# Modulation of the first norm in four parts of two blocks, used at once by the first gate and up tiles; the recurrence's output norm at other fills

## Chip, cores and metric

The kernel runs on one core of a Trainium2 chip. The metric is the device time of one execution in microseconds (us): the median of the runs of the kernel before is 2604.66 us.

## What is computed

The reference runs a first block of two layers and then a second block of one layer over 512 tokens of width 1024. What matters here is its beginning:

```
c_act = silu(c)
mod = c_act @ ada_w[0] + ada_b[0]            # 1024 x 9216
sh1, sc1, g1, ... = split(mod, 9)
h = rms_norm(x, ln_ffn1) * (1 + sc1) + sh1
x = x + 0.5 * g1 * ((silu(h @ wg) * (h @ wu)) @ wd)
```

and, late in the program, the recurrence of the second block (HGRN): gates f, keys, queries and values from h, a chunked scan over heads, `o * rsqrt(mean(o*o) + eps) * out_norm * silu(g)`, and a projection. The output is compared in float32. Each product of large matrices is made of three float32r matmuls: high times high, high times low, low times high.

## The kernel before, in words

Everything lies transposed in on-chip memory: x, h_hi and h_lo are eight blocks of 128 features by 512 tokens. A weight tile is 1024 x 256 (1 MB). It arrives in `w_raw` (two slots), ACT rounds it to `w_hi_t` (`conv`, L981, two halves), POOL subtracts to get `w_lo_t` (L809, two halves), and PE uses it for two output blocks of 128 rows. An up op of the feed-forward part takes gate tiles (slot 0, banks 0 and 1) and up tiles (slot 1, banks 2 and 3) by turns; `i` counts such pairs. ACT takes the Silu of the gate banks (L1142), DVE multiplies (L1607), ACT rounds (L1145) and DVE subtracts (L1611).

**The opening** makes the 16 columns-of-128 of shift and scale (8 each, "m blocks") that the first norm needs. They are c_act times the first 2048 columns of `ada_w[0]`, 8 MB of weights. Blocks 0 and 1 come through PE from `ada_pe` (1 MB, 16 calls with one moving column, L2085). Blocks 2 to 7 come through DVE: `row_a` multiplies eight rows-of-128 of 768 columns by a column of `cact` and adds them up (L1473, L1476). Blocks 8 to 15 are `row_b`, eight times 1024 columns. A sum over partitions by PE follows (`first_sums`, L2064, one moving column each). x arrives behind `ada_pe` and the first quarter of `ada_a`; ACT squares it (L1065), PE transposes it (L2093), ACT copies it to x (L1061), PE sums the squares (L2099), ACT makes the inverse root in bank 6 (L1094, L1097). When all 16 blocks are there, `ada_fin` makes `mod` and `gain` (L1453, L1443); then per block of h: `start_scaled` on DVE (L1521), h_hi on ACT (L1101), `start_low` on DVE (L1527), and `start_units` on PE (L1895 to L1897), which does the whole first gate tile as the blocks of h come. The first up tile follows by `unit` (L1912, L1913, L1917).

The order of every engine's work is written out by hand. SP's queue issues the loads in program order, with waits between. DVE runs `ada_step`s between its other work: 20 in the first up op, 5 ahead of the multiplies of each `i` (L1427, L1430, 128 x 1024); they make the later modulation out of `ada_raw`, four slots, so that SP's issue of step s waits for step s-4.

**The recurrence** follows `hgrn_sequence()`: a list of steps that each engine reads for its own part. A `fill` is half of a 128-row block of the input projection on PE; steps put in with `after(k, step)` follow k fills later. `lev` steps (j, s) are the levels of the scan: DVE's `update` (L1265, L1281, L1282, L1286) feeds PE's products (L1837, L1843), and `keep` (L1295, L1303) stores the level before. `prep` scales gates and keys (L1318, L1319), `rest` steps subtract weights on DVE (L1311), `hn` is the output norm (L1333, L1335), `lo` its low part (L1341, L1342).

Of the kernel before, what the change touches and what calls it, by code (L numbers as in the profile page):

```python
# [8 lines left out]
F32 = mybir.dt.float32  # L9
# [5 lines left out]
P = 128  # L15
# [273 lines left out]
def hgrn_sequence():  # L289
# [37 lines left out]
    for j in range(4):  # L327
# [10 lines left out]
        for slot in range(12):  # L338
# [28 lines left out]
def build_program(nc, ins, out):  # L367
    ops, T = make_plan()
    with ExitStack() as ctx:
# [54 lines left out]
        ada_pe = w_raw[:, 1]  # L424
        ada_a = scr[:, 0:6144].rearrange("p (k n) -> p k n", k=KB)
        ada_a_acc = hidden[:, 2304:3072]
        ada_b = [scr[:, c:c + 2048].rearrange("p (k n) -> p k n", k=2) for c in (6144, 0, 2048, 8192)]
        ada_b_acc = hidden[:, 3072:4096]
# [3 lines left out]
        H_BANK = (ps[4], ps[5], ps[2])  # L432
# [48 lines left out]
        ada_pe_in = sem("ada_pe_in")  # L481
        c_in = sem("c_in")
        x_init = sem("x_init")
        ada_a_in = [sem(f"ada_a_in{i}") for i in range(4)]
        ada_b_in = [sem(f"ada_b_in{i}") for i in range(4)]
        pat_in = sem("pat_in")
        ada_dv_ok = sem("ada_dv_ok")
        ada_pe_ok = sem("ada_pe_ok")
# [159 lines left out]
        def _(sp):  # L648
# [42 lines left out]
            def first_a(q):  # L691

                sp.dma_start(ada_a[:, 2 * q:2 * q + 2, :], first_w[:, 2 * q:2 * q + 2, TW:4 * TW]).then_inc(ada_a_in[q], 16)

            def first_b(q):

                sp.dma_start(ada_b[q], first_w[:, 2 * q:2 * q + 2, D:2 * D]).then_inc(ada_b_in[q], 16)
# [6 lines left out]
            for q in range(1, 4):  # L704
                first_a(q)
            first_b(0)
            sp.wait_ge(ada_dv_ok, 3)
            first_b(1)
            small_rows(0, 9)
            sp.wait_ge(ada_dv_ok, 6)  # L710
            first_b(2)
            small_rows(9, len(rows))
            sp.wait_ge(init_p, 9)
            sp.wait_ge(sq_done, 4)
            first_b(3)
            weight(0, 0, tile_src("ffn1_wg", 0, 0, KB)[:, :, 0:TW], skip_wait=True)
            sp.wait_ge(ada_pe_ok, 1)
            weight(1, 1, tile_src("ffn1_wu", 0, 0, KB)[:, :, 0:TW], skip_wait=True)
# [3 lines left out]
            for op in ops:  # L722
                if op.kind == "up":
# [11 lines left out]
                    for i in range(op.nb // 2):  # L735
# [4 lines left out]
                        for s in steps[:RING - 1]:  # L740
# [3 lines left out]
                        for s in steps[RING - 1:]:  # L744
# [228 lines left out]
        def _(act):  # L973
# [97 lines left out]
            for op in ops:  # L1071
                nxt = op.t0 + 2
                if op.kind in ("norm", "final"):
# [18 lines left out]
                    if late is None:  # L1092
                        act.wait_ge(ssum_mm, 2)
                        act.activation(ps[6][:], ps[6][:], ACT.Ln, bias=eps, scale=1.0 / D).then_inc(ln_ok, 1)  # L1094
                        lns[0] += 1
                        act.wait_ge(ln_ok, lns[0])
                        act.activation(ps[6][:], ps[6][:], ACT.Exp, scale=-0.5).then_inc(root_ok, 2)  # L1097
                        conv(0, 0)
                        for kb in range(DB):
                            act.wait_ge(h_t, op.h0 + 2 * kb + 2)  # L1100
                            act.activation(blk(h_hi, kb), H_BANK[kb % 3][:], ACT.Identity, bias=shift_col(op, kb))\  # L1101
                               .then_inc(h_hi_s, 2)
                            if kb == 2:
                                conv_half(1, 1, 0)
                            elif kb == 4:
                                conv_half(1, 1, 1)
                        act.wait_ge(init_d, 2)
                        act.activation(small[:, 6:8], small[:, 6:8], ACT.Exp).then_inc(init_a, 1)
# [1168 lines left out]
```

## Time and profile before

| | |
|---|---|
| runs, median (lowest to highest) | 2604.66 us (2604.43 to 2604.90), 3 runs |
| the profiled execution's own time | 2604.72 us |
| its span | 2602.9 us |
| PE busy share of the span | 98% |
| DVE, ACT, POOL busy share | 42%, 35%, 38% |
| moved from and to memory | 312 MB, mean 120 GB/s |

### The profile page before, as it was taken

What the parts mean: (1) busy time and instruction counts of PE and PEld (TensorE: products, weight loads), DVE (VectorE), ACT (ScalarE), POOL (GpSimd) and SP (SyncE); (2) the same over time, 40 slices, a digit from 0 to 9 for tenths busy, and PEclk for the clock granted to TensorE, in tenths of its full rate; (3) what the DMA queues carried; (4) which work ended last, traced back from release to release, by engine and by line L of the source; (5) the groups of instructions that cost most, each with busy time, mean ns of one, the idle gap of its engine ahead of it and who ended that gap; (6) DMA issues with size and microseconds to landing.
All of it is one profiled execution on the core that took longest, in us unless ns stands there. A gap on an engine that the chain in (4) does not pass through costs nothing.

```text
span 2602.9 us, 30201 instructions
## 1 busy us (share of the span) xinstructions
PE 2554.0 (98%) x12530; PEld 2121.7 (82%) x12530; DVE 1093.0 (42%) x1542; ACT 910.6 (35%) x1395; POOL 997.3 (38%) x404
## 2 busy tenths in 40 slices
PE   5999999999999999999999999999999999999999
PEld 4888888776888888888888988888888888888887
DVE  6726254445532325854445255211156555512213
ACT  3222225555422223422224333222254444423324
POOL 1445444221444444444444444444430000444442
PEclk8999999999999999999999999999999999999999
DMA  8545343111333343545452323323222221333231
GB/s 287 200 164 195 118 157 128 63 64 49 114 130 129 130 138 106 202 154 186 138 190 86 115 81 130 115 96 126 93 87 87 71 69 49 96 99 97 93 97 71
DMA packets 249215, 312.13 MB, mean 120 GB/s; under 512 B 7357, under 2 KB 227150, under 8 KB 248951
## 3 DMA queue, kind: packets, MB, share of 16 engines
q1 hardware_dynamic: 246762, 308.88, 35.8%
q8 instruction: 99, 1.62, 0.3%
q10 hardware_dynamic: 2316, 1.33, 0.2%
q14 instruction: 38, 0.30, 0.0%
HBM read 308.07 MB, written 4.74 MB: 120 GB/s over the span
## 4 chain that ended last, share of the span: by engine, by line
PE 94%; DVE 3%; issue 1%; ACT 1%; POOL 0%; DVEq 0%; ACTq 0%
PE bank L1917 21%; PE bank L1912 21%; PE bank L1913 20%; PE bank L1929 5%; PE bank L1930 5%; PE bank L1934 5%; PE bank L1895 2%; PE bank L1896 2%; PE bank L1897 2%; PE bank L1944 1%; PE bank L1945 1%; PE bank L1946 1%; PE bank L1751 1%; PE bank L1837 1%; PE bank L1771 1%
## 5 line engine op out<-in xcount | busy, mean ns | idle before, releaser
L809 POOL TENSOR_TENSOR w_lo_t<-w_raw,w_hi_t 128x1024 fp32r<-128x1024 f32 (+1 forms) x400 | 997.1, 2512 | 1580.6 <-ACT w_hi_t L981 1580.2
L981 ACT CAST w_hi_t<-w_raw 128x1024 fp32r<-128x1024 f32 (+1 forms) x432 | 424.9, 1032 | 696.2 <-PE bank L1917 576.4
L1912 PE MATMUL bank<-h_hi,w_hi_t 128*128 128x512 f32 x1648 | 642.1, 390 | 0.0
L1913 PE MATMUL bank<-h_lo,w_hi_t 128*128 128x512 f32 x1648 | 641.2, 389 | 0.0
L1917 PE MATMUL bank<-h_hi,w_lo_t 128*128 128x512 f32 x1648 | 415.2, 391 | 0.0
L1912 PEld LDWEIGHTS bank<-h_hi,w_hi_t 128*128 128x128 f32 x1648 | 309.3, 188 | 64.3 <-issue 0.5
L1913 PEld LDWEIGHTS bank<-h_lo,w_hi_t 128*128 128x128 f32 x1648 | 309.4, 188 | 64.2 <-issue 0.2
L1917 PEld LDWEIGHTS bank<-h_hi,w_lo_t 128*128 128x128 f32 x1648 | 309.3, 188 | 64.0
L1430 DVE SCALAR_TENSOR_TENSOR scr<-scr,cact 128x1024 f32<-128x1024 f32 x112 | 253.4, 2262 | 76.3 <-DMA scr<-in_ada_w 68.2
L1912 PE MATMUL bank<-act_hi,w_hi_t 128*128 128x512 f32 x720 | 280.3, 389 | 0.3 <-DVE x L1632 0.2
L1913 PE MATMUL bank<-act_lo,w_hi_t 128*128 128x512 f32 x720 | 280.1, 389 | 0.0
L1607 DVE TENSOR_TENSOR bank<-hidden,bank 128x512 f32<-128x512 f32 x88 | 61.1, 694 | 438.2 <-ACT hidden L1142 438.2
L1632 DVE SCALAR_TENSOR_TENSOR x<-bank,half,x 128x512 f32<-128x512 f32 x88 | 66.1, 751 | 338.1 <-PE bank L1917 260.9
L1142 ACT ACTIVATE hidden<-bank 128x512 f32<-128x512 f32 x88 | 52.6, 598 | 368.6 <-PE bank L1917 368.6
L1917 PE MATMUL bank<-act_hi,w_lo_t 128*128 128x512 f32 x720 | 178.7, 389 | 0.1
L1912 PEld LDWEIGHTS bank<-act_hi,w_hi_t 128*128 128x128 f32 x720 | 135.1, 188 | 29.2 <-DVE x L1632 0.6
L1917 PEld LDWEIGHTS bank<-act_hi,w_lo_t 128*128 128x128 f32 x720 | 135.1, 188 | 28.5 <-POOL w_lo_t L809 0.5
L1913 PEld LDWEIGHTS bank<-act_lo,w_hi_t 128*128 128x128 f32 x720 | 135.2, 188 | 28.1
L1929 PE MATMUL bank<-act_hi,w_hi_t 128*128 128x512 f32 x320 | 128.1, 400 | 0.1
L1930 PE MATMUL bank<-act_lo,w_hi_t 128*128 128x512 f32 x320 | 124.7, 390 | 0.0
L1929 PE MATMUL bank<-h_hi,w_hi_t 128*128 128x512 f32 x288 | 121.1, 421 | 0.0
L1934 PE MATMUL bank<-act_hi,w_lo_t 128*128 128x512 f32 x320 | 114.3, 390 | 0.0
(267 smaller groups left out, 3335.5 us busy)
## 6 DMA issues: line engine op xcount, KB each, us to landing
scr<-in_ada_w SPq DMA_DIRECT2D x128, 512.0 KB, 6.7
w_raw<-in_ffn_wg SPq DMA_DIRECT2D x44, 1024.0 KB, 5.4
w_raw<-in_ffn_wu SPq DMA_DIRECT2D x44, 1024.0 KB, 5.4
w_raw<-in_ffn_wd SPq DMA_DIRECT2D x32, 1024.0 KB, 5.0
w_raw<-in_mlp_w SPq DMA_DIRECT2D x32, 1024.0 KB, 5.3
w_raw<-in_hgrn_w_in SPq DMA_DIRECT2D x16, 1024.0 KB, 5.5
w_raw<-in_ffn_wd SPq DMA_DIRECT2D x16, 768.0 KB, 4.3
w_raw<-in_attn_w_qkv SPq DMA_DIRECT2D x12, 1024.0 KB, 5.1
```

The lines of the kernel that those rows point to most:

```text
L809: nc.gpsimd.tensor_tensor(w_lo_t[:, t % 2, k], w_raw[:, t % 2, k], w_hi_t[:, t % 2, k].bitcast(F32), ALU.subtract).then_inc(w_lo, 1)
L981: act.copy(w_hi_t[:, slot, k], w_raw[:, slot, k]).then_inc(w_hi, 1)
L1142: act.activation(blk(hidden, 4 + (2 * i + b) % 4), ps[b][:], ACT.Silu).then_inc(act1, 1)
L1430: dve.scalar_tensor_tensor(acc, src, cact[:, kb:kb + 1], acc, ALU.mult, ALU.add).then_inc(ada_ch, 1)
L1607: dve.tensor_tensor(ps[2 + b][:], blk(hidden, 4 + (2 * i + b) % 4), ps[2 + b][:], ALU.mult).then_inc(v_done, 1)
L1632: ins_ = dve.scalar_tensor_tensor(xb, acc[:], gate_col(op, nb), xb, ALU.mult, ALU.add)
L1912: pe.matmul(dst, w, blk(m_hi, kb), start=kb == 0, stop=False)
L1913: pe.matmul(dst, w, blk(m_lo, kb), start=False, stop=False)
L1917: last = pe.matmul(dst, w_lo_t[:, slot, kb, b * P:(b + 1) * P], blk(m_hi, kb), start=False, stop=kb == kbs - 1)
L1929: pe.matmul(dst, w, blk(m_hi, kb), start=kb == 0, stop=False)
L1930: pe.matmul(dst, w, blk(m_lo, kb), start=False, stop=False)
L1934: last = pe.matmul(dst, w_lo_t[:, slot, kb, b * P:(b + 1) * P], blk(m_hi, kb), start=False, stop=kb == kbs - 1)
```

## The change

- **Modulation.** The 16 blocks come in four parts. Part p holds shift blocks 2p, 2p+1 and scale blocks 2p, 2p+1 (512 columns, 2 MB). Part 0 is made by PE alone (32 calls of one moving column). In parts 1 to 3, DVE adds up three blocks (`rows`, 384 columns, eight of them) and PE makes the fourth (8 calls) and the three sums over partitions.
- **Use.** After part p is there, `part_mod` makes its gain and shift, h blocks 2p and 2p+1 are made, and `start_tile` uses them in the gate tile (s = 0, banks 0, 1) and then in the up tile (s = 1, banks 2, 3). h goes through banks 4 and 6.
- **Loads.** x is first, then both weight tiles, then parts 0 and 1; part 2 follows the transposes, part 3 waits for `part_mm` 1. The first bias and gain rows come early by loads of their own; the other small rows come after parts 2 and 3. The three transposes of `vrow` move behind both tiles.
- **Behind it.** ACT converts tile 0 ahead of the copies of x and tile 1 ahead of h, takes Silu before the next conversion in the first pair, and DVE's first five `ada_step`s come after the first pair's multiplies; SP's first `ada_step` loads come after the next pair of tiles.
- **Recurrence.** `prep` of j > 0 comes one fill later, `hn` two fills earlier (4 and 5), `lo` at 6 and 9 instead of 8 and 9.

```diff
     def unit_done(u):
         if kind == "f":
-            after(1, ("prep", j, u % 2))
+            after(2 if j else 1, ("prep", j, u % 2))
...
                     for b in range(2):
-                        after(6 + b, ("hn", j, b))
-                        after(8 + b, ("lo", j, b))
+                        after(4 + b, ("hn", j, b))
+                        after(6 + 3 * b, ("lo", j, b))
...
-        H_BANK = (ps[4], ps[5], ps[2])
+        H_BANK = (ps[4], ps[6])
...
+            def part(p, q):
+                for half in range(2):
+                    c0 = half * D + 2 * p * P
+                    sp.dma_start(part_w[p][:, 2 * q:2 * q + 2, half * TW:half * TW + TW],
+                                 first_w[:, 2 * q:2 * q + 2, c0:c0 + TW]).then_inc(part_in[p][q], 16)
...
-            sp.dma_start(ada_pe, first_w[:, :, 0:TW]).then_inc(ada_pe_in, 16)
-            first_a(0)
+            sp.dma_start(early_rows[0:2 * DB, :], ...).then_inc(early_in, 16)
+            sp.dma_start(early_rows[2 * DB:3 * DB, :], ...).then_inc(early_in, 16)
             sp.dma_start(x_nat, ...).then_inc(xin, 16)
...
+            weight(0, 0, tile_src("ffn1_wg", 0, 0, KB)[:, :, 0:TW], skip_wait=True)
+            weight(1, 1, tile_src("ffn1_wu", 0, 0, KB)[:, :, 0:TW], skip_wait=True)
+            for p in range(2):
+                for q in range(4):
+                    part(p, q)
             sp.wait_ge(init_p, 9)
             sp.wait_ge(sq_done, 4)
...
+            for q in range(4):
+                part(2, q)
+            small_rows(0, 4)
+            sp.wait_ge(part_mm, 1)
+            for q in range(4):
+                part(3, q)
+            small_rows(4, len(rows))
...
-                        for s in steps[:RING - 1]:
+                        ahead = 0 if first and i == 0 else RING - 1
+                        for s in steps[:ahead]:
                             ada_step(s)
...
@@ scalar
+            conv(0, 0)
             act.wait_ge(sq_done, 10)
             for kb in range(DB):
                 x_block(kb)
...
+                        act.wait_ge(init_d, 2)
+                        act.activation(small[:, 6:8], small[:, 6:8], ACT.Exp).then_inc(init_a, 1)
+                        conv(1, 1)
                         for kb in range(DB):
                             act.wait_ge(h_t, op.h0 + 2 * kb + 2)
...
-                        conv_at(0, nxt, i, 2)
+                        early = op.t0 == i == 0
+                        if not early:
+                            conv_at(0, nxt, i, 2)
...
@@ vector
+            def rows(p, q):
+                acc = part_acc[p]
+                dve.wait_ge(part_in[p][q], 16 * 2)
+                for kb in (2 * q, 2 * q + 1):
+                    src, c = part_w[p][:, kb, 0:3 * P], cact[:, kb:kb + 1]
+                    if kb == 0:
+                        ins_ = dve.tensor_scalar(acc, src, c, None, ALU.mult)
+                    else:
+                        dve.wait_ge(part_dv, KB * (p - 1) + kb)
+                        ins_ = dve.scalar_tensor_tensor(acc, src, c, acc, ALU.mult, ALU.add)
+                    ins_.then_inc(part_dv, 1)
+
+            def part_mod(p):
+                bank, a, b = part_sum[p], slice(2 * p, 2 * p + 2), slice(DB + 2 * p, DB + 2 * p + 2)
+                dve.wait_ge(part_mm, p + 1)
+                link(dve.tensor_tensor(bank[:, 16:18], bank[:, b], vec[:, b], ALU.add))
+                dve.scalar_tensor_tensor(gain[:, 0, 0, a], bank[:, 16:18], 1.0, ...)
+                link(dve.tensor_tensor(mod[:, 0, a], bank[:, a], vec[:, a], ALU.add))
...
+            for p in range(4):
+                part_mod(p)
+                start_scaled(2 * p)
+                start_scaled(2 * p + 1)
+                if p < 3:
+                    rows(p + 1, 0)
+                start_low(2 * p)
+                start_low(2 * p + 1)
+                for q in range(1, 4 if p < 3 else 1):
+                    rows(p + 1, q)
+            dve.memset(small[:, 5:6], 0.0).then_inc(mod_ok, 1)
...
@@ tensor
+            def sums(p, q, blocks):
+                pe.wait_ge(part_in[p][q], 16 * 2)
+                for kb in (2 * q, 2 * q + 1):
+                    for i in blocks:
+                        col = DB * (i // 2) + 2 * p + i % 2
+                        mm = pe.matmul(part_sum[p][:, col:col + 1], part_w[p][:, kb, i * P:(i + 1) * P],
+                                       cact[:, kb:kb + 1], ...)
+                return mm
...
+                for p in range(4):
+                    for s in range(2):
+                        for kb in (2 * p, 2 * p + 1):
+                            pe.wait_ge(h_hi_s, 2 * kb + 2)
+                            start_tile(op, s, kb)
+                        if p < 3:
+                            for q in (2 * s, 2 * s + 1):
+                                sums(p + 1, q, (3,))
+                    if p < 3:
+                        pe.wait_ge(part_dv, KB * (p + 1))
+                        for i in range(3):
+                            col = DB * (i // 2) + 2 * (p + 1) + i % 2
+                            mm = pe.matmul(part_sum[p + 1][:, col:col + 1], part_acc[p + 1][...], ones[:, 0:1], ...)
+                        mm.then_inc(part_mm, 1)
...
             pe.wait_ge(ssq_done, 9)
             pe.matmul(ps[6][:], ones[:], ssq[:], start=True, stop=True).then_inc(ssum_mm, 2)
+            for q in range(4):
+                mm = sums(0, q, (0, 1, 2, 3))
+            mm.then_inc(part_mm, 1)
```

`start_tile(op, s, kb)` issues six matmuls: for one block kb of h it does high times high, then low weights times high, for both output blocks of tile s (four matmuls), waits for h_lo, and does high weights times low (two matmuls).

## Rows read from the trace of the kernel before

**Rows 1.** The page, its part 1: busy us by engine.

```profile
PE 2554.0 (98%) x12530; PEld 2121.7 (82%) x12530; DVE 1093.0 (42%) x1542; ACT 910.6 (35%) x1395; POOL 997.3 (38%) x404
```

**Rows 2.** Busy time by stretches: PE, PEld, DVE, ACT, POOL, then PEclk, DMA share, GB/s.

```profile
28.00:29.00 1.00, 0.36 (x1) 0.00 (x0) 0.83 (x2) 0.60 (x1) 0.00 (x0) 0.59 1.03 300
...
52.00:53.00 1.00, 1.00 (x6) 0.83 (x5) 0.90 (x3) 0.92 (x2) 0.59 (x1) 0.96 1.11 356
```

**Rows 3.** Timeline of the opening, PE (start us, us, engine line).

```profile
7.25 6.96 PE L2085 MATMUL bank<-cact,w_raw 128*128 128x1 f32 x32 [3.82 <-DMA w_raw<-in_ada_w]
...
17.07 5.35 PE L2093 MATMUL bank<-ident,scr 128*128 128x128 f32 x28 [2.86 <-DMA scr<-in_x]
...
25.90 1.47 PE L2064 MATMUL bank<-ones,hidden 128*128 128x1 f32 x12 [2.28 <-DVE hidden L1476]
...
27.23 1.13 PE L2099 MATMUL bank<-ssq,ones 128*128 128x512 f32 x2
...
38.97 3.57 PE L2064 MATMUL bank<-ones,hidden 128*128 128x1 f32 x16 [3.91 <-DVE hidden L1476]
...
47.97 0.77 PE L1895 MATMUL bank<-h_hi,w_hi_t 128*128 128x512 f32 x1 [5.43 <-DVE h_lo L1527]
```

**Rows 4.** Timeline, PE and DVE, at the first pairs of tiles.

```profile
71.85 1.02 PE L2118 MATMUL bank<-hidden 33*8 33x512 f32 x2
...
73.02 0.50 PE L1912 MATMUL bank<-h_hi,w_hi_t 128*128 128x512 f32 x1
```

**Rows 5.** Who waited for whom, PE, 1940 to 2260 us.

```profile
PE bank L1837 <- DVE scr L1282: 5.0, 3, 1.7
PE bank L1843 <- DVE scr L1282: 1.9, 3, 0.6
```

**Rows 6.** The chain that ended last, in the opening (start us, us, what).

```profile
50.02 0.43 PE bank L1896
...
53.10 0.23 PE bank L1896
```

**Rows 7.** Timeline of the opening, ACT and POOL.

```profile
21.34 4.01 ACT L1061 COPY x<-bank 128x512 f32<-128x512 f32 x8
...
39.20 1.99 ACT L981 CAST w_hi_t<-w_raw 128x1024 fp32r<-128x1024 f32 x2 [9.46 <-DMA w_raw<-in_ffn_wg]
...
40.32 4.64 POOL L809 TENSOR_TENSOR w_lo_t<-w_raw,w_hi_t 128x1024 fp32r<-128x1024 f32 x2 [39.88 <-ACT w_hi_t L981]
...
45.95 2.00 ACT L1101 ACTIVATE h_hi<-bank,mod 128x512 fp32r<-128x512 f32 x3 [4.76 <-DVE bank L1521]
```

**Rows 8.** Timeline of the opening, DVE.

```profile
21.37 4.38 DVE L1476 SCALAR_TENSOR_TENSOR hidden<-scr,cact,hidden 128x768 f32<-128x768 f32 x4 [0.30 <-DMA scr<-in_ada_w]
...
28.76 2.67 DVE L1476 SCALAR_TENSOR_TENSOR hidden<-scr,cact,hidden 128x1024 f32<-128x1024 f32 x2 [0.17 <-DMA scr<-in_ada_w]
...
42.58 0.18 DVE L1453 TENSOR_TENSOR mod<-bank,vec 128x16 f32<-128x16 f32 x1 [3.65 <-PE bank L2064]
42.79 2.20 DVE L1443 SCALAR_TENSOR_TENSOR gain<-mod,vec 128x8 f32<-128x8 f32 x1
...
45.09 2.07 DVE L1521 SCALAR_TENSOR_TENSOR bank<-x,gain,bank 128x512 f32<-128x512 f32 x3
```

**Rows 9.** Timeline of DVE alone, first pairs of tiles.

```profile
59.54 9.49 DVE L1430 SCALAR_TENSOR_TENSOR scr<-scr,cact 128x1024 f32<-128x1024 f32 x4
...
91.96 0.69 DVE L1607 TENSOR_TENSOR bank<-hidden,bank 128x512 f32<-128x512 f32 x1
```

**Rows 10.** Timeline of PE in the recurrence, second round.

```profile
2042.01 1.06 PE L1837 MATMUL bank<-scr 128*128 128x128 f32 x8
...
2054.81 1.13 PE L1837 MATMUL bank<-scr 128*128 128x128 f32 x8 [1.74 <-DVE scr L1282]
```

**Rows 11.** Timeline of DVE there.

```profile
2040.35 0.68 DVE L1281 TENSOR_TENSOR scr<-scr 128x512 f32<-128x512 f32 x1
...
2059.84 0.55 DVE L1318 TENSOR_SCALAR scr<-scr,small 128x512 f32<-128x512 f32 x1 [2.11 <-ACT scr L900]
```

More of the change, by code:

```diff
@@ L423, in build_program @@
         ada_raw = scr[:, 4096:8192].rearrange("p (s n) -> p s n", s=4)
[L424 to L428, printed above, removed]
+        PART_AT = (0, 4096, 8192, 0)
+        part_w = [scr[:, c:c + 4096].rearrange("p (k n) -> p k n", k=KB) for c in PART_AT]
+        part_acc = [hidden[:, c:c + 3 * P] for c in (0, 2304, 2688, 3072)]
+        part_sum = [ps[7 if p % 2 else 5] for p in range(4)]
+        early_rows = hidden[0:3 * DB, 1792:1792 + P]
         x_nat = scr[:, 8192:12288].rearrange("p (t d) -> p t d", t=TB)
@@ L480, in build_program @@
         ada_in = [sem(f"ada_in{i}") for i in range(4)]
[L481 removed]
         c_in = sem("c_in")
         x_init = sem("x_init")
[L484 to L485 removed]
+        part_in = [[sem(f"part_in{p}{q}") for q in range(4)] for p in range(4)]
+        part_dv = sem("part_dv")
+        part_mm = sem("part_mm")
+        early_in = sem("early_in")
+        early_mm = sem("early_mm")
+        early_ok = sem("early_ok")
         pat_in = sem("pat_in")
[L487 to L488 removed]
         small_in = sem("small_in")
@@ L743, in _ @@
                             pair(i + 1)
-                        for s in steps[RING - 1:]:
+                        for s in steps[ahead:]:
                             ada_step(s)
@@ L1601, in _ @@
                                .then_inc(bias_sb, 1)
-                        for s in ada_steps(op, i) if op.ada else ():
+                        late = op.t0 == i == 0
+                        for s in ada_steps(op, i) if op.ada and not late else ():
                             ada_step(s)
@@ L1612, in _ @@
                                               blk(a_hi_t, 2 * i + b).bitcast(F32), ALU.subtract).then_inc(a_lo_s, 1)
+                        for s in ada_steps(op, i) if late else ():
+                            ada_step(s)
                         if pre_norm and op.t0 == pre_norm.t0:
@@ L2081, in _ @@
-            pe.wait_ge(init_a, 1)
-            pe.wait_ge(ada_pe_in, 16)
-            for b in range(2):
-                for kb in range(KB):
-                    mm = pe.matmul(ps[5][:, b:b + 1], ada_pe[:, kb, b * P:(b + 1) * P],
-                                   cact[:, kb:kb + 1], start=kb == 0, stop=kb == KB - 1)
-            mm.then_inc(ada_pe_ok, 1)
+            pe.wait_ge(early_in, 16 * 2)
+            pe.transpose(ps[4][:, 0:3 * DB], early_rows, ident[0:3 * DB, 0:3 * DB]).then_inc(early_mm, 1)
@@ new lines, in sums @@
+            def sums(p, q, blocks):
[4 more added lines that the diff above has]
+                        mm = pe.matmul(part_sum[p][:, col:col + 1], part_w[p][:, kb, i * P:(i + 1) * P],
+                                       cact[:, kb:kb + 1], start=kb == 0 and i == blocks[0], stop=kb == KB - 1,
+                                       skip_group_check=True)
+                return mm
@@ new lines, in start_tile @@
+            def start_tile(op, s, kb):
+                t = op.t0 + s
+                for b in range(2):
+                    if kb % 4 == b == 0:
+                        pe.wait_ge(w_hi, 2 * t + kb // 4 + 1)
+                    pe.matmul(ps[2 * s + b][:], w_hi_t[:, s, kb, b * P:(b + 1) * P], blk(h_hi, kb), start=kb == 0, stop=False)
+                if kb % 4 == 0:
+                    w_half(t, kb // 4)
+                for b in range(2):
+                    pe.matmul(ps[2 * s + b][:], w_lo_t[:, s, kb, b * P:(b + 1) * P], blk(h_hi, kb), start=False, stop=False)
+                pe.wait_ge(h_lo_s, 2 * kb + 2)
+                for b in range(2):
+                    mm = pe.matmul(ps[2 * s + b][:], w_hi_t[:, s, kb, b * P:(b + 1) * P], blk(h_lo, kb),
+                                   start=False, stop=kb == KB - 1)
+                    if kb == KB - 1:
+                        mm.then_inc(blk_mm, 1)
@@ new lines, in start_units @@
+            def start_units(op):
+                for p in range(4):
[10 more added lines that the diff above has]
+                            col = DB * (i // 2) + 2 * (p + 1) + i % 2
+                            mm = pe.matmul(part_sum[p + 1][:, col:col + 1], part_acc[p + 1][:, i * P:(i + 1) * P],
+                                           ones[:, 0:1], start=False, stop=True, skip_group_check=True)
+                        mm.then_inc(part_mm, 1)
+                pe.wait_ge(cst_in, 16 * 18)
+                for grp, (c0, n) in enumerate(((0, 72), (128, 72), (V_LN, V_COLS - V_LN))):
+                    mm = pe.transpose(ps[4][:, c0:c0 + n], vrow[0:n, grp, :], ident[0:n, 0:n])
+                mm.then_inc(init_p, 1)
```

154 lines of the change are left out of this document (50 added, 104 removed).

## The prediction

> **What bounds it now.** The page first: PE is busy for 98% of the span [rows 1], so away from its stalls the kernel is as long as PE's work. The stretches by microsecond come next. In the opening the clock granted to PE is 0.59 in the 29th us and 0.96 only in the 53rd [rows 2]. The timeline of PE [rows 3] shows the real stall: the first large product starts at 47.97, and nothing before it is large. From there PE has no gap that counts until 73.02, where the first product of the third tile starts, behind two matmuls for the bias at 71.85 [rows 4]. So the opening is worth what it does to one number, the start of that third tile. The rest of PE's stalls that this change touches is in the recurrence: 5.0 and 1.9 us [rows 5].
>
> **PE's two speeds.** Spacing of large matmuls is 0.43 us at half clock and 0.23 at full [rows 6]. A one-column float32 call costs two instructions: 3.57/8 = 0.45 us a call at 38.97 (half), 1.47/6 = 0.245 at 25.90 (full) [rows 3]. The 16 calls at 7.25 take 6.96, 0.435 each: seven busy microseconds of such calls did not raise the clock. The drop at 28 came after a stretch in which PE did such calls and one sum of squares [rows 2, 3]. I take it that one-column calls don't hold the clock.
>
> **When part 0 is there.** x landed at 17.07 behind 1.8 MB (`ada_pe` and the first quarter of `ada_a`) that no longer stand ahead of it [rows 3]; at 300 to 356 GB/s [rows 2] this is 5 to 6 us, so about 11.5. ACT then has the squares (17.07 to 21.34, 4.3 us), tile 0's conversion (1.99, now ahead of the copies) and the copies (4.01 [rows 7]): 11.5 + 4.3 + 2.0 = 17.8, to 21.8. PE's 28 transposes lie under ACT; the last four need the third copy, 19.3; with 1.13 for the sum of squares [rows 3] PE is free at about 21. The inverse root on ACT ends at 23 and is hidden. Part 0's loads are 6.3 MB after the start and land at 21 to 23, with PE's calls following them. Then come 32 calls: at 0.435 they take 13.9, at 0.245 7.8. The clock has only four transposes and one sum after 17, so I take 2 us at full and the rest at half: part 0 is summed at **34**. All at full gives 28.5, all at half 35.5. Before, the sums ended at 42.54 [rows 3]: 8.5 us earlier now.
>
> The timeline shows that transposes do raise the clock: 28 of them in 5.35 us. The Trainium skill (TensorE: Matmul & The Clock Gate, Part 4: PE-mode transpose) says that transposes don't engage the full clock. By that the sum of squares would run at half clock too and part 0 would be summed at 35.5.
>
> **One part.** Hand-over: three small DVE operations 0.55 (0.18 each [rows 8]), first `start_scaled` and h_hi 0.86 + 0.69 [rows 7, 8], 0.05: PE is idle for 2.2 us. Before, the gain took 2.20 at 42.79 [rows 8], because POOL subtracted until 44.96 [rows 7]; now POOL is done with both tiles at about 29, so that wait goes, and `rows` meets no POOL. Then on PE: four products 0.9, a wait for h_lo to 3.8 (DVE: two scaled 1.4, two `rows` 1.05, one low 0.75), two more products and the second block 1.8, giving 5.6; four one-column calls 1.0; twelve products of the up tile 2.7; four calls 1.0; three sums 0.7: **11.0 us** a part at full clock, 24 products being 5.4 of it. DVE: 4.5 for h and the first two rows, then six rows at 0.66 (1.1 for 768 columns, 1.33 for 1024 [rows 8], so 1 ns a column over 0.28), 8.5: hidden by PE with 2 us to spare. At half clock throughout, PE needs some 17.
>
> The first part begins cold: products from 36.2 on at 0.43 until the clock rises, as it rose 4 us after 47.97 [rows 2, 3], here broken by one-column calls: 13.3. So parts 0, 1, 2 end at 47.3, 58.3, 69.3; the last needs no sums, 7.6: **76.9**. Transposes of `vrow` 0.5, bias matmuls 1.17 [rows 4]: the third tile starts at **78.6** instead of 73.02, **+5.6**. In words: two tiles used to stream in 24 us; in parts they take 43, because three hand-overs (3 x 2.9) and 33 one-column calls (8.0) are now among them, and the 8.5 us gained ahead don't pay for that.
>
> **Behind it: DVE is late.** Five `ada_step`s lay ahead of the first pair's multiplies (59.54: four in 9.49 [rows 9]), under PE's first tiles. Now they begin 2.7 us after the third tile's start (blocks of `vec` from the late transposes 1.6, multiplies, a_hi, a_lo), end at +13; bias 0.9, three steps 3.9, transpose and reduce 2.5, two steps with POOL in the way 5: the second pair's multiply comes at +25.5 where PE wants its bank at +21.8. Before, that multiply (91.96 [rows 9]) was 2 us early. I take **+4**; 0 and +6 are the ends. SP's wait for `part_mm` has part 3, the small rows and the next pair behind it; all land by 50, long before 76. The 32 issues at 0.4 us are ahead of the transfers.
>
> **Recurrence.** The stall of 1.74 at 2054.81 comes three times, that of 0.6 three times [rows 5, 10]. `prep` waits 2.11 us for ACT at 2059.84 [rows 11] ahead of the level that stalls by 0.64; one fill later it is out of the way: -1.9. `hn` (1.39) now stands ahead of the multiply at 2040.35 [rows 11], whose level PE reaches at 2042.01 [rows 10]: a new stall of 1.05 there, 0.3 after it, and none at the later level, since DVE has the same work in the same time less one `prep`, plus one `lo`: -0.4 a round, -1.1. Together **-3**; ends -6.9 (all stalls gone) and +1.3 (the new stalls on top of the old).
>
> **Sum.** 5.6 + 4 - 3 = +6.6 on the profiled execution's 2604.72, which is the median (2604.66) within 0.1: **2611.3 us**. 0.2%, about what a measurement can tell from no change, is 5.2 us.
>
> **Rivals.**
> 1. The clock stays full through part 0's calls. For it: it outlived 12 such calls at 25.90; against: it fell at 28 right after. It saves 5.5 on part 0 and 2.3 on the first part: 2603.5, not slower. It decides if the granted clock is 1.0 from the sum of squares to part 0's last call. Chance 0.2.
> 2. The late steps hide, since `ada_step` runs at 1.3 us where POOL is idle. Then only 5.6 - 3: 2607.3. Chance 0.2; with rival 1, 2599.5, chance 0.1.
> 3. The clock falls back between parts: 4 us without large products separate two bursts. Each part at half costs 5.5 more; one to two of them: 2617 to 2622. Against: before, it outlived four such microseconds after 22.4. Chance 0.1.
> 4. The recurrence gives all 6.9 or nothing: +-3.5 on any case, in the range.
>
> My forecast has 0.4. The range goes from rival 1 with 2 to one late fall of the clock: 2598.5 to 2620. Slower by over 0.2%: forecast's larger part and rival 3, 0.51. Within: rivals 1 and 2 and the rest, 0.35. Faster: 0.14.
>
> **What would show it.** The third tile's first product at 78 to 79 (71 if the clock holds); part 0's calls 0.44 apart; gaps of 2.2 us on PE ahead of each part; 10 to 12 us between the three `part_mod`s; a PE stall of 3 to 5 us ahead of the fifth tile, released by DVE's multiply; in the recurrence the 0.64 stalls gone and stalls of about 1 us at an earlier level. A third tile ahead of 74 would prove the sum wrong in one-column calls or in x's landing.

## The result, and the profile after

The kernel with the change takes 2622.12 us (median of 4 runs, 2621.65 to 2623.14) against 2604.55 before: a ratio of 1.0068, 95% interval 1.0055 to 1.0080. It is slower by 17.6 us, where the prediction said 6.6; the side is right, the size lies outside the range (up to 2620). The profiled execution took 2623.14 us, its span is 2621.3, and 18.4 us separate it from the profiled one of before. This is where they lie.

PE, timeline of the opening up to the third tile (start us, us, engine line ... what it waited for):

```profile
21.25 1.12 PE L2135 MATMUL bank<-ident,scr 128*128 128x128 f32 x4 [3.92 <-ACT x L1061]
22.16 1.92 PE L2139 MATMUL bank<-ssq,ones 128*128 128x512 f32 x2
23.86 13.65 PE L2082 MATMUL bank<-cact,scr 128*128 128x1 f32 x64
39.88 1.19 PE L2093 MATMUL bank<-h_hi,w_hi_t 128*128 128x512 f32 x2 [2.37 <-ACT h_hi L1104]
...
51.94 1.22 PE L2093 MATMUL bank<-h_hi,w_hi_t 128*128 128x512 f32 x2 [2.15 <-ACT h_hi L1104]
...
64.77 1.22 PE L2093 MATMUL bank<-h_hi,w_hi_t 128*128 128x512 f32 x2 [2.15 <-ACT h_hi L1104]
...
76.44 0.73 PE L2093 MATMUL bank<-h_hi,w_hi_t 128*128 128x512 f32 x2 [2.15 <-ACT h_hi L1104]
...
85.14 0.50 PE L1925 MATMUL bank<-h_hi,w_hi_t 128*128 128x512 f32 x1
```

Read the starts downward. Part 0's calls now begin at 23.86 and end at 37.5, 5 us ahead of the sums of before (42.54, [rows 3]), not 8.5. Four gaps ahead of an `h_hi` product mark the four hand-overs. The third tile's first product comes at 85.14, before at 73.02 [rows 4]: **+12.1 us**. The two products in 1.22 us after a gap, against 0.73, already show the clock. The stretches show it plainly (busy PE, PEld, DVE, ACT, POOL, then PEclk, DMA share, GB/s):

```profile
18.00:20.00 2.00, 0.00 (x0) 0.00 (x0) 0.22 (x3) 2.00 (x3) 1.13 (x1) 0.99 1.10 347
20.00:22.00 2.00, 0.75 (x4) 0.76 (x5) 0.00 (x0) 2.00 (x5) 2.00 (x2) 0.50 1.11 349
...
50.00:52.00 2.00, 0.06 (x1) 0.06 (x1) 1.88 (x5) 0.80 (x2) 0.00 (x0) 0.67 1.09 379
52.00:54.00 2.00, 2.00 (x5) 1.57 (x6) 1.97 (x5) 0.55 (x1) 0.00 (x0) 0.50 1.10 348
...
64.00:66.00 2.00, 1.23 (x3) 1.04 (x4) 1.97 (x4) 1.35 (x2) 0.00 (x0) 0.58 0.00 0
...
78.00:80.00 2.00, 2.00 (x6) 1.54 (x5) 0.28 (x2) 0.35 (x1) 0.00 (x0) 0.50 0.53 135
...
114.00:116.00 2.00, 0.86 (x2) 0.80 (x3) 1.94 (x4) 0.93 (x2) 0.00 (x0) 0.50 0.89 271
116.00:118.00 2.00, 2.00 (x6) 1.52 (x6) 2.00 (x3) 2.00 (x3) 0.72 (x1) 0.50 1.08 382
118.00:120.00 2.00, 2.00 (x9) 1.59 (x8) 1.90 (x2) 0.15 (x1) 2.00 (x1) 0.76 0.44 137
```

The clock fell from 2.4 to 1.2 GHz (0.99 to 0.50) while PE waited ahead of the last four transposes, again at the second and third hand-over, and once more at 78, behind the first products that follow the last hand-over. The last three rows belong to the second loss, a wait of 7.94 us ahead of the fifth tile and a cold start behind it. First PE's wait, then the DVE rows that lead to it:

```profile
115.14 0.77 PE L1925 MATMUL bank<-h_hi,w_hi_t 128*128 128x512 f32 x1 [7.94 <-DVE bank L1618]
```

```profile
90.57 9.35 DVE L1434 SCALAR_TENSOR_TENSOR scr<-scr,cact 128x1024 f32<-128x1024 f32 x4
...
100.64 2.66 DVE L1434 SCALAR_TENSOR_TENSOR scr<-scr,cact 128x1024 f32<-128x1024 f32 x2
103.56 1.28 DVE L1434 SCALAR_TENSOR_TENSOR scr<-scr,cact 128x1024 f32<-128x1024 f32 x1 [0.26 <-DMA scr<-in_ada_w]
104.88 1.25 DVE L1441 STREAM_TRANSPOSE scr<-scr 128x1024 f32<-128x1024 f32 x1
106.16 1.22 DVE L1442 TENSOR_REDUCE ada_r<-scr 128x32 f32<-128x1024 f32 x1
110.93 2.11 DVE L1431 TENSOR_SCALAR scr<-scr,cact 128x1024 f32<-128x1024 f32 x1 [3.56 <-DMA scr<-in_ada_w]
113.15 1.29 DVE L1434 SCALAR_TENSOR_TENSOR scr<-scr,cact 128x1024 f32<-128x1024 f32 x1
114.35 1.29 DVE L1618 TENSOR_TENSOR bank<-hidden,bank 128x512 f32<-128x512 f32 x2
```

The second pair's multiply stands at the end of all this, at 114.35 (before: 91.96, [rows 9]); PE was done with that pair at 107.2. Two waits stand in it: 3.56 us for an `ada_step`'s load, and, on ACT, the fifth tile, converted at 106.72 only because SP issued its load at 99.00, behind step 7's wait for a slot. The second pair's Silu, which the multiply needs, comes behind that conversion and was ready at 109.7. The stretch from the third tile to the recurrence takes 10.2 us more than before: the wait is **+7.9**, and the other **+2.3** are mostly the cold start (the ten products behind the wait, nearly all at half clock, cost 1.8). The recurrence begins 22.3 us late (DVE's first small operation there at 1978.60, before at 1956.29) and gives back **3.9**: 22.3 - 3.9 = 18.4. The row that stands in place of the two of [rows 5] (what PE waited for in the recurrence, us in total, times, longest):

```profile
PE bank L1850 <- DVE scr L1286: 3.1, 3, 1.0
```

### The profile page after: what moved, and what is told of

It reads as the page before. It is cut to its first block, busy times and chain, and to the rows that moved or that the text cites. A ratio compares the mean times of both kernels' runs of the same rounds, so it can differ in the third digit from the quotient of the medians.

```text
span 2621.3 us, 30389 instructions
## 1 busy us (share of the span) xinstructions
PE 2572.3 (98%) x12601; PEld 2137.7 (82%) x12601; DVE 1090.8 (42%) x1562; ACT 910.6 (35%) x1395; POOL 997.9 (38%) x404
## 4 chain that ended last, share of the span: by engine, by line
PE 92%; DVE 3%; issue 1%; ACT 1%; DMA 0%; POOL 0%; SPq 0%; DVEq 0%; ACTq 0%
PE bank L1930 20%; PE bank L1925 20%; PE bank L1926 20%; PE bank L1942 5%; PE bank L1943 5%; PE bank L1947 5%; PE bank L1908 2%; PE bank L1909 1%; PE bank L1910 1%; PE bank L1957 1%; PE bank L1958 1%; PE bank L1959 1%; PE bank L1850 1%; PE bank L1764 1%; PE bank L1784 1%
```

## The experiments

A version is compared with the kernel before in alternating executions on its chip, and the ratio with its interval belongs to that; where parts are traced, it is by its one profiled execution. `V` stands for "the start of the third tile", and "to the recurrence" is the time from V to DVE's first small operation of the recurrence: 1883.3 us before (1956.29 - 73.02), 1893.5 after.

### The recurrence by itself

The kernel before with the three edits of `hgrn_sequence` (x1), with `prep` alone (x11), and with `hn` and `lo` alone (x12).

```diff
-            after(1, ("prep", j, u % 2))
+            after(2 if j else 1, ("prep", j, u % 2))      # x1, x11
...
-                        after(6 + b, ("hn", j, b))
-                        after(8 + b, ("lo", j, b))
+                        after(4 + b, ("hn", j, b))        # x1, x12
+                        after(6 + 3 * b, ("lo", j, b))
```

> The kernel before with the three edits of the recurrence's order alone. My theory (the recurrence gave back 3.9 us of the 22.3 us that the opening lost, as the two traces differ by 22.3 us at the recurrence's start and 18.4 us at the end): 3.9 us less than before, 2600.7 us, PE's waits for DVE in the recurrence 3.1 us instead of 6.9. Rival (the stalls only moved, because the later opening shifted loads against the recurrence): within 1 us of before.

> The kernel before with only the scaling of gates and keys (prep) one fill later. Theory (prep's wait for ACT holds up the level after it): the three waits of 0.64 us in the recurrence go, those of 1.74 stay or lose up to 1.0 each (one prep less ahead of them); 1.9 to 4.7 us less than before, 2599.6 to 2602.4 us. Rival (the gain is of hn's place): within 0.5 us of before.

> The kernel before with only the output norm's steps (hn, lo) at their new fills. Theory (DVE's work ahead of the later level is the same, only its place moves): a new wait of about 1 us at an earlier level in each of three rounds, the waits of 1.74 less by about as much and those of 0.64 staying: within 1 us of before. Rival (the norm's place is what gives): 2 to 4 us less.

x1: 2600.20 us, ratio 0.9985 (0.9976 to 0.9994), profiled 2600.2, 4.5 below before's profiled 2604.72 and 4.0 below the median of its own comparison, 2604.20. x11: 2599.69, 0.9981 (0.9972 to 0.9990). x12: 2605.36, 1.0003 (0.9995 to 1.0012). PE's waits in the recurrence of x11, then of x12:

```profile
PE bank L1837 <- DVE scr L1282: 3.2, 3, 1.5
```

```profile
PE bank L1837 <- DVE scr L1282: 4.5, 5, 1.0
PE bank L1843 <- DVE scr L1282: 1.9, 3, 0.6
```

Before there were 5.0 + 1.9 [rows 5]. `prep` alone takes the total to 3.2; the norm alone leaves 6.4, since it swaps each wait of 1.74 for one of 1.0 and one of 0.7. All of the recurrence's gain is `prep`'s.

### The steps behind the second pair

x2 is the changed kernel with the first op's 20 `ada_step`s spread over pairs 1 to 3 (none behind the first). x3 issues the next pair's tile loads ahead of the step loads in the second pair too. x4 puts DVE's first five steps back ahead of the first pair's multiplies.

```diff
     pairs = op.nb // 2                                    # x2, ada_steps
+    if op.t0 == 0:
+        pairs, i = pairs - 1, i - 1
+        if i < 0:
+            return range(0)
...
-    ahead = 0 if first and i == 0 else RING - 1           # x3, SP
+    ahead = 0 if first and i <= 1 else RING - 1
...
-    late = op.t0 == i == 0                                # x4, DVE
+    late = False
```

> The changed kernel, with the 20 modulation steps of the first up op spread over its pairs 1 to 3 instead of 0 to 3, so that DVE has none right behind the late first pair and the next pair of tiles is not loaded behind them. Theory (the idle 7.9 us of PE ahead of the fifth tile, and 2.3 us at half clock after it, come from the five steps that now stand behind the first multiplies): 10.2 us less than the change, 2611.9 us, no wait of PE for DVE's multiply. Rival (any work of DVE there is too much, the 20 steps do not fit in three pairs): a wait of 3 to 8 us at the fifth or a later tile, 2615 to 2622 us.

> The changed kernel, with the next pair of tiles loaded ahead of steps 5 to 7 in SP's queue; DVE's order stays. Theory A (the loads: tile 4 is issued only at 99.0 us behind a step's slot, ACT's conversion of it waits 15.8 us for it and holds up the Silu): the wait of 7.9 us goes down to 0 to 2, 2612 to 2614 us. Theory B (DVE's own queue of ten steps ahead of the second pair's multiply): the conversion is early, but the multiply stays at 110 us or later, PE waits 4 to 8 us, 2617 to 2622 us. I hold B for the larger part.

> The changed kernel, with DVE's first five steps ahead of the first pair's multiplies again, as before the change (SP's order stays). Theory (the steps' loads cannot start before the last part's shift and gain are made, so the steps are late in either place): PE waits some 3 us at the fourth tile for bank 2 and 3 to 6 us at the fifth, in sum 2620 to 2626 us. Rival (the new place of the steps is what costs): the wait of 7.9 us goes, 2612 us.

x2: 2614.56, ratio 1.0038 (1.0025 to 1.0051). PE's waits behind the third tile are now two, and its waits in the rest of the kernel are as after:

```profile
107.43 0.47 PE L1929 MATMUL bank<-h_hi,w_hi_t 128*128 128x512 f32 x1 [0.70 <-issue]
...
130.37 0.50 PE L1929 MATMUL bank<-h_hi,w_hi_t 128*128 128x512 f32 x1 [0.94 <-DVE bank L1622]
```

To the recurrence it takes 1886.5, 7.0 less than after, of the 10.2 that were lost there. By the starts of DVE's later multiplies, these two waits are 2.2 of the remaining 3.2 us. Another 0.85 is a fall of the clock far behind, at 640, after a wait of PE of 1.17 that stands in the kernel before too, without a fall there:

```profile
640.88 0.79 PE L1946 MATMUL bank<-act_hi,w_hi_t 128*128 128x512 f32 x1
```

The traces of x3, x6, x10 and x14 have this short fall as well, those of before and after do not; what decides it stays open.

x3: 2619.62 (2616.97 to 2624.76), 1.0061 (1.0047 to 1.0074). x4: 2619.40 (2616.62 to 2622.23), 1.0058 (1.0044 to 1.0073). Their runs lie up to 8 us apart, which hides small effects; only the profiled executions tell the parts. In both of these part 0's calls took 10.5 us, not 13.65, and V is 80.9 and 80.8, although neither edit touches the opening. The clock fell ahead of the last transposes, as in after, but was back at 2.4 GHz from 24.4, among the first calls, and fell again at 27.8 with PE at nothing but one-column calls. Stretches in x3:

```profile
22.00:24.00 2.00, 2.00 (x6) 0.96 (x5) 0.09 (x2) 1.52 (x4) 1.21 (x1) 0.50 1.10 348
24.00:26.00 2.00, 2.00 (x18) 2.00 (x18) 0.00 (x0) 1.91 (x4) 0.00 (x0) 0.91 1.11 349
26.00:28.00 2.00, 2.00 (x20) 2.00 (x19) 0.00 (x0) 1.17 (x2) 1.70 (x1) 0.95 1.10 347
28.00:30.00 2.00, 2.00 (x11) 2.00 (x11) 0.00 (x0) 0.00 (x0) 2.00 (x2) 0.50 1.11 349
```

So openings with the same order of work differ by 3.1 us in part 0. PE's waits in x3, then in x4:

```profile
107.71 0.76 PE L1925 MATMUL bank<-h_hi,w_hi_t 128*128 128x512 f32 x1 [4.70 <-issue]
```

```profile
92.34 0.47 PE L1925 MATMUL bank<-h_hi,w_hi_t 128*128 128x512 f32 x1 [0.42 <-ACT w_hi_t L981]
...
99.57 2.08 PE L1930 MATMUL bank<-h_hi,w_lo_t 128*128 128x512 f32 x4 [2.10 <-POOL w_lo_t L809]
...
110.42 0.47 PE L1925 MATMUL bank<-h_hi,w_hi_t 128*128 128x512 f32 x1 [2.75 <-issue]
```

In x3 the wait is 3.2 us shorter and 4.7 are left, but not all of that is the loads. DVE's multiplies of the first pair begin 0.3 us behind V there, and 2.0 behind it in after, since a small operation ahead of them met the end of one of POOL's subtractions instead of the start of the next. After's row, then x3's:

```profile
84.81 2.31 DVE L1558 TENSOR_TENSOR vec<-vec 128x8 f32<-128x8 f32 x1
```

```profile
80.60 0.55 DVE L1558 TENSOR_TENSOR vec<-vec 128x8 f32<-128x8 f32 x1
```

That is 1.7 of the 3.2; the earlier tile loads are left with about 1.5. Of the 4.7, 1.9 us are still DVE's wait for a step's load (at 96.67). From V to the recurrence x3 gains only 1.6 us, since the clock stayed low for 5.4 us behind the shorter wait (3.8 in after) and fell once more at 642. The old order of the steps (x4) splits the wait into three, 5.3 in sum, on the tiles' conversion and low weights as well. Only x2, with no step behind the first pair, removes it. x2 relieves DVE's queue and SP's (the fifth tile's load is issued at 86.63 there, not 99.00) together. So the steps at that place are the cause; how the rest of the wait divides between DVE's own work and the loads of the steps, the runs do not separate.

### Part 0

x5 puts ACT's conversion of tile 0 behind the copies of x. x7 puts 32 extra transposes ahead of the last four and 14 useless large products among part 0's calls; in it, the shift blocks of part 0 lack their first terms. x13 makes only the calls for every second block of `cact` (part 0's shift and scale lack half their terms).

```diff
-            conv(0, 0)                                    # x5, ACT
             act.wait_ge(sq_done, 10)
             for kb in range(DB):
                 x_block(kb)
+            conv(0, 0)
...
+    for n in range(32):                                   # x7, PE, ahead of the last block's transposes
+        pe.transpose(ps[5][:, ...], x_nat[:, n % 4, 0:P], ident[:])
...
-    mm = sums(0, q, (0, 1, 2, 3))
+    for blocks in ((0, 1), (2, 3)):
+        mm = sums(0, q, blocks)
+        if (q, blocks[0]) != (3, 2):
+            for _ in range(2):
+                pe.matmul(ps[1][:], w_hi_t[:, 0, 0, 0:P], w_hi_t[:, 0, 0:2, :], ...)
...
     for kb in (2 * q, 2 * q + 1):                         # x13, sums
+        if p == 0 and kb % 2:
+            continue
```

> The changed kernel, with ACT's conversion of tile 0 behind the copies of x, as it was before. Theory (ACT waited 1.85 us for the tile's load and took 2.0 for the conversion, so the copies, the last transposes, the sum of squares and with them part 0's calls came 3.7 us later than needed): the first part's modulation is made at 33.8 us instead of 37.55, 3.7 us less than the change, 2618.4 us; up to 3 us less on top where the clock is still full at the start of part 0's calls. Rival (part 0's calls would wait for its loads instead): 0 to 1.5 us less.

> The changed kernel, with 32 more transposes of no use in PE's wait for the copies of x, and 14 large products of no use between part 0's one-column calls (two behind every fourth call). Theory (one-column calls alone do not hold the clock; with large work among them it stays full): calls at 0.245 us instead of 0.435, 7.8 us and 3.2 for the products instead of 13.65, part 0 made at 34.5 to 35.5, the first part without its slow start, 3 to 5 us less than the change, 2617 to 2619 us. Rival (the clock falls anyway between 20 and 28 us): the products run at 0.43 and add 6 us, 2628 us.

> The changed kernel with part 0's calls for every second block of c_act alone: 16 calls with one column in place of 32 (its modulation for shift and scale blocks 0 and 1 lacks half its terms). Its loads are the same. Theory (part 0 is late by what PE takes for one call at half clock): the 13.65 us of the 32 calls become 6.8, the first hand-over comes at 30.7 instead of 37.5, the three later parts keep their length, the third tile starts at 78.3 instead of 85.1, and the kernel takes about 2615.4 us (6.8 less than the changed kernel's 2622.1). Rival (part 0's loads, the conversion on ACT or the inverse root set it, as the run with the conversion behind the copies hinted): PE waits for loads among the calls, the first hand-over comes no earlier than 34, and the kernel takes 2618.5 us or more.

x5: 2620.74, ratio 1.0060 (1.0048 to 1.0073), V 82.7. The opening of PE:

```profile
17.06 0.66 PE L2135 MATMUL bank<-ident,scr 128*128 128x128 f32 x4 [1.20 <-ACT x L1061]
17.55 1.02 PE L2139 MATMUL bank<-ssq,ones 128*128 128x512 f32 x2
...
21.95 8.27 PE L2082 MATMUL bank<-cact,scr 128*128 128x1 f32 x38 [3.37 <-DMA scr<-in_ada_w]
```

The sum of squares comes 4.6 us earlier and at full clock (1.02 for two instructions, 1.92 after). Then PE waits 3.37 us for part 0's load, and that wait costs the clock: part 0 is ready at 35.8 instead of 37.5. Only 1.75 of 3.7 us came.

x7: 2623.02, ratio 1.0071 (1.0058 to 1.0085), part 0 ready at 37.6 as after.

```profile
17.40 3.66 PE L2134 MATMUL bank<-ident,scr 128*128 128x128 f32 x32
21.14 0.65 PE L2137 MATMUL bank<-ident,scr 128*128 128x128 f32 x4
21.63 1.02 PE L2141 MATMUL bank<-ssq,ones 128*128 128x512 f32 x2
22.49 0.95 PE L2082 MATMUL bank<-cact,scr 128*128 128x1 f32 x8
...
28.21 1.70 PE L2082 MATMUL bank<-cact,scr 128*128 128x1 f32 x8
```

Transposes filled ACT's gap and held the clock through it: the sum is at 1.02 again, and through the first sixteen calls four take 0.95. By 28.21 four calls take 1.70: two large products per four calls did not hold the clock, and cost what the first half had gained.

x13: 2617.18 (2613.91 to 2617.57), 1.0051 (1.0035 to 1.0066). Its profiled execution is the fastest:

```profile
21.52 1.92 PE L2141 MATMUL bank<-ssq,ones 128*128 128x512 f32 x2
23.23 4.00 PE L2084 MATMUL bank<-cact,scr 128*128 128x1 f32 x32
29.94 1.19 PE L2095 MATMUL bank<-h_hi,w_hi_t 128*128 128x512 f32 x2 [2.70 <-ACT h_hi L1104]
```

No load is waited for; with 16 calls instead of 32 part 0 is ready at 27.2. That execution had the full clock through nearly all its calls (0.25 each); the others, of which there is no trace, lie 3.0 to 3.7 us above it, as 16 calls at 0.43 would (2.9). In the profiled one part 0 is ready 10.3 us earlier than after: 6.8 for half the calls, 2.8 for their clock, 0.6 for an earlier start. V is 7.9 earlier; most of the 2.4 between lies in the first hand-over, which now meets POOL's subtraction of tile 1 (to 31.1): DVE's first two `start_scaled` take 3.85 us, against 1.42 at later parts. In the median -4.9 us came of the -6.8. PE's calls set part 0; the next limits are POOL for its use and, for the start of the calls, the load at 21.95 (x5).

### The hand-overs

x6 has eight useless large products on PE in each of the three later hand-overs.

```diff
                         mm.then_inc(part_mm, 1)
+                        for _ in range(8):
+                            pe.matmul(part_sum[p][:], w_hi_t[:, 0, 0, 0:P], blk(h_hi, 2 * p), ...)
```

> The changed kernel, with eight large products of no use (128 x 512, into the bank that is free at that time) in each of the three gaps behind the sums of parts 1 to 3; 24 more matmuls, 5.5 us of PE's time at full clock. Theory (PE's clock falls in or after the gaps and the one-column calls because nothing large runs there for about 4 us; the clock, not the gaps, made 12.8 us of the second part): the granted clock stays 1.0 from the middle of the first part, part_mods 11.0 to 11.3 us apart, the last part 7.6 us long, 4 us less than the change, 2618 us. Rival (the clock falls whatever stands in the gap, or the products delay the parts): the same as the change or up to 5 us more.

x6: 2616.72 (2614.19 to 2619.61), ratio 1.0048 (1.0036 to 1.0061). V is 80.7, 4.4 less than after (0.3 of it from an earlier part 0). Parts 1 and 2 take 10.9 us each and the last, to V, 9.2; in after they took 12.8, 11.7 and 10.8. Stretches at the second and third hand-over:

```profile
52.00:54.00 2.00, 1.70 (x7) 1.06 (x7) 2.00 (x4) 0.39 (x1) 0.00 (x0) 1.00 1.10 349
...
62.00:64.00 2.00, 1.69 (x7) 0.74 (x5) 1.96 (x4) 1.31 (x2) 0.00 (x0) 1.00 0.00 0
```

PEclk is 1.00 where it was 0.50 and 0.58 after: the products take the idle time alone, and what they do for the clock is worth 4.1 us. Whether the idle time alone made the clock fall, or it together with the one-column calls and sums ahead of it, x6 doesn't tell: it fills only the first.

### The changed kernel mended

x10 is the changed kernel with the edits of x2, x5 and x6 together.

> The changed kernel with three edits together: steps spread over pairs 1 to 3, conversion of tile 0 behind the copies, eight products of no use in each gap behind the sums. Theory (the 22.3 us are 12.1 of a later third tile plus 10.2 behind it, and the edits act on separate pieces: 1.75 us, 4.4 us, and 10.2 less 1.6 that stayed): third tile at 79.0 us, no wait over 1 us behind it, 2623.1 - 14.8 = 2608.4 us by the profiled run, still 8 us over the recurrence's edits alone, because parts of 11 us and the one-column calls stay. Rival (the pieces overlap, one takes the other's place): 2611 us or more.

x10: 2609.07, ratio 1.0018 (1.0009 to 1.0027); profiled 2609.57 with V 78.9 and one wait of 1.58 us ahead of the seventh tile. The separate effects add up to within 1.2 us. What stays, 9 us above x1, is in the main the design: V is 5.9 us later than before even with the clock held between parts. Behind V 2.9 are lost, 1.8 by that wait and 0.85 by the short fall of the clock (at 635 here), which x14 has as well.

### The kernel before, mended

x9 is the kernel before with the recurrence's edits and the gain read from the bank, where `mod` in on-chip memory was read before. x8 is the same with seven useless large products on PE ahead of the first real one. x14 is x8 with `prep` as the only edit of the recurrence.

```diff
+                if count == 1:                            # DVE, in place of ("g", 0)
+                    link(dve.tensor_tensor(ps[5][:, 16:24], ps[5][:, 8:16], vec[:, 8:16], ALU.add))
+                    dve.scalar_tensor_tensor(gain[:, 0, 0, :], ps[5][:, 16:24], 1.0, ...)
...
+            for _ in range(7):                            # x8, x14, PE
+                pe.matmul(ps[3][:], w_hi_t[:, 0, 0, 0:P], w_hi_t[:, 0, 0:2, :], start=True, stop=True)
```

> The kernel before with the recurrence's edits and the first gain made from a bank, without the products of no use. The run with both took 2597.8 us, its first product started 2.0 us earlier and at full clock. Theory (the wait for POOL was 2.0 us, but h comes from DVE every 1.48 us a block, and at full clock PE waits for h in each block, so the clock gives little): 2598.0 to 2598.6 us. Rival (the clock at the first products is worth 2 us and the gain nothing behind it): 2599.5 to 2600.2 us.

> The kernel before with the recurrence's edits, with the first gain made from a bank instead of two operands of on-chip memory (one more small DVE operation, as the change does it), and with seven large products of no use on PE between the last one-column sum and the first product. Theory (the gain's 2.20 us are a wait for POOL's subtraction; the first products run at half clock only because nothing large runs before them): the first scaled block starts 2.0 us earlier, the first products are at full clock or rise sooner, 1 to 2 us more; 3 to 4 us less than the recurrence's edits alone (2600.2), 2596.2 to 2597.2 us. Rivals: the 2.20 us are the operation's own (then 0 to 2 less), or the products of no use run past the first block of h and delay it (then more by up to 1).

> The kernel before with three things: prep of j > 0 one fill later, the gain read from the bank (so that it isn't held up by POOL), and seven useless large products ahead of the first one, so that the first tile starts at full clock. Theory (the gains lie in different places and add up): prep alone gave 2599.69, 0.5 less than all three edits of the recurrence, whose run with gain and products gave 2597.8; so 2597.3 us, ratio 0.9972, third tile's first product at 69.7, recurrence waits of 0.9, 0.9 and 1.5. Rival (no sum, since prep alone leaves larger waits behind a recurrence that starts at another time): 2598.5 or more.

x9: 2598.37, ratio 0.9977 (0.9968 to 0.9986). x8: 2597.82, 0.9975 (0.9965 to 0.9985). x14: **2596.82**, 0.9972 (0.9961 to 0.9983), the fastest version here. The gain in x8, against 2.20 us at 42.79 in [rows 8], then PE's first products in x8 and in x9:

```profile
42.55 0.17 DVE L1455 SCALAR_TENSOR_TENSOR gain<-bank,vec 128x8 f32<-128x8 f32 x1
```

```profile
42.17 3.33 PE L2114 MATMUL bank<-w_hi_t 128*128 128x512 f32 x7
45.90 0.47 PE L1899 MATMUL bank<-h_hi,w_hi_t 128*128 128x512 f32 x1 [0.40 <-DVE h_lo L1531]
```

```profile
46.08 0.77 PE L1899 MATMUL bank<-h_hi,w_hi_t 128*128 128x512 f32 x1 [3.59 <-DVE h_lo L1531]
```

The part of the change that could have helped the opening is thus had without the parts: V goes from 73.0 to 71.8 with the gain, and to 69.7 with the products too, while the runs of x8 and x9 differ by 0.6 us only, inside their intervals.

## Why the prediction was wrong in size

Three terms failed: when part 0 is summed (+3.5), that the clock stays full between the parts (most of +3.0), and how late DVE is behind the third tile, with the clock behind that wait put at nothing (+6.2). By its own steps, predicted and measured in the profiled execution:

| step | predicted | measured | off by |
|---|---|---|---|
| part 0 is summed | 34 | 37.5 | +3.5 |
| parts 0, 1, 2 | 13.3, 11.0, 11.0 | 12.3, 12.8, 11.7 | +1.5 |
| last part, to the third tile | 9.3 | 10.8 | +1.5 |
| DVE late behind it | 4 | 7.9 + 2.3 | +6.2 |
| recurrence | -3.0 | -3.9 | -0.9 |
| sum | +6.6 | +18.4 | +11.8 |

- **When part 0 is there.** x landed at 11.6 (said 11.5) and the squares ended as said. By its own prices (2 us at 0.245 a call, the rest at 0.435) the step gives 33.4; it wrote 34. Missed: ACT's conversion waited 1.85 us for tile 0's load, which the step took as free, and the last transposes and the sum ran at half clock. The step gave the full clock for 2 us there because transposes had raised it before [rows 3]; but PE's idle 3.92 us ahead of them, in the same sum, were not held against it. x5 and x7 show both: with 1.2 us of idle time (x5) or none (x7) the sum takes 1.02 instead of 1.92. The price of a call (0.435 at half clock) was right: 13.65 us for 32. That one-column calls do not hold the clock was right as well: it fell among them in x3 and x4. In x7 it fell even with two large products to every four calls.
- **One part.** 2.2 us of idle PE per hand-over (2.15), DVE's rows hidden, 0.95 for four calls: right. Wrong was "11.0 a part at full clock": **rival 3**, with 0.1, is what happened. The clock fell at or just behind every hand-over from the second on. Each fall cost 1.9, 0.8 and 1.6 us (the parts of after less those of x6), not the 5.5 that the rival gave; that the time came out at the rival's 2622 is luck, since most of what was missing lay elsewhere. x6 shows the cause: with PE busy in the gap the parts take 10.9 and 9.2, next to the 11.0 and 9.3 of the sum. The argument against the rival was that the clock had outlived four microseconds without large work behind 22.4 in the old opening. That was one execution: in x1, with the same opening, it fell at 24.4.
- **DVE is late.** The mechanism and the place were right (fifth tile, released by the multiply), the size was not. PE wanted the bank at V + 22.0 (said 21.8), the multiply came at V + 29.2 (said 25.5). The step had DVE's order, but left out DVE's wait of 3.56 us for a step's load, which SP issues behind waits for slots and behind the second pair's tiles, and the small operation at 84.81, which took 2.31 beside POOL's subtraction (to 87.1) and with which the steps began 1.9 us later than said. The last two steps took 3.5 instead of 5, POOL's share included. The late tile load, which it also left out, is about 1.5 of the 7.9 (x3). And it left out that PE starts cold after so long a wait: up to 2.3. The end of +6 was too near.
- **Recurrence.** The sum came near (x1: -4.0 in the median, -4.5 in the profiled execution), with the new wait of 1.03 where 1.05 was said and without the further 0.3. Its two terms were not right: `prep` alone gives it all (x11), more than twice the -1.9 of the step, since it shortens the waits of 1.74 too; the -1.1 put down to `hn` and `lo` is nothing (x12). That they summed to -3 is in part luck.
- **The range** took in one late fall of the clock; there were four after part 0. It had no place for several misses at once, of which each wait of PE brings the next, the clock behind it. Its chance for slower, 0.51, is also more than the 0.4 and 0.1 that it is made of.

The Trainium skill (TensorE: Matmul & The Clock Gate, Part 4: PE-mode transpose) has transposes not engage the full clock. By the runs it is otherwise here: 32 transposes in 3.66 us held the clock of x7 for the sum behind them, 1.02 us, where with PE idle it was 1.92. Its half clock for that sum came true, but for another reason, the idle time.

## What to carry to other kernels

Splitting a producer so that its consumer can start early pays only if the pieces come faster than the consumer needs them. Count each hand-over as its idle time plus the clock behind it; here three hand-overs of 2.15 us cost 4.1 us more through the clock, and useless products in the gaps got these back (x6). And when work is moved behind a deadline, walk every queue that it passes (DVE's steps, SP's loads, the slots that they wait for) up to the next deadline: the wait appeared two tiles later and was the largest single term.

## What the runs showed of the hardware

- With the same order of work in the opening, the 32 calls took 13.65 us (after, x2, x6) or 10.55 (x3, x4). In all five the clock fell to 1.2 GHz ahead of the last transposes; in x3 and x4 it was back at 2.4 GHz from about 24.3 to 27.7, and fell again while PE ran one-column calls back to back. In after PE ran 32 of them at half clock for 13.65 us without a rise.
- A small DVE operation with two operands in on-chip memory waits for POOL's running subtraction: the gain took 2.20 us [rows 8], and 0.17 when one of the two came from a bank (x9). The Trainium skill (SBUF — State Buffer, SBUF: two separate sides) says so of a DVE operation with two SBUF inputs, and the trace agrees with these two numbers.
- Seven large products that nobody needs, in a gap of 3.6 us, let the first tile start at full clock in x8 (0.23 spacing in place of 0.43), and V came 2.0 us earlier in the trace. The profiled executions of x8 and x9 are 1.9 apart as well, the medians only 0.6; which of the two is nearer stays open.
